# Loading w_down in two transfers of 1 MB a group instead of four of 512 KB

**Profiler page.** The page is one execution under the profiler, slowest core; times in us unless marked ns, Lnnn a source line. Parts: engine busy times, 40 slices in busy tenths (PEclk is TensorE's granted clock), DMA queues, the critical chain, the costliest instruction groups (busy, mean ns, idle before and its releaser), DMA issues.

```text
span 2710.6 us, 50301 instructions
## 1 busy us (share of the span) xinstructions
PE 2651.4 (98%) x20814; PEld 2534.1 (93%) x20814; DVE 1770.5 (65%) x2261; ACT 1099.5 (41%) x1411; POOL 650.9 (24%) x320
## 2 busy tenths in 40 slices
PE   9999999999999999999999999999999999999997
PEld 7999998777999988779999999999999999999997
DVE  4686944766522343432287878888788887888786
ACT  5312124535322211222234545555455454555555
POOL 1545434676444322334400000000000000000000
PEclk9999999999999999999999999999999999999998
DMA  6743445565533556543337877777887777777762
GB/s 188 143 105 101 106 121 172 148 192 160 182 93 93 159 192 202 187 134 118 114 115 192 213 194 210 207 201 207 219 248 193 205 200 196 198 190 214 200 172 89
DMA packets 522264, 458.68 MB, mean 169 GB/s; under 512 B 34633, under 2 KB 455343, under 8 KB 520111
## 3 DMA queue, kind: packets, MB, share of 16 engines
q1 hardware_dynamic: 442680, 338.53, 42.6%
q10 hardware_dynamic: 67739, 72.86, 8.8%
q0 software_dynamic: 11648, 44.50, 8.4%
HBM read 357.78 MB, written 83.66 MB: 163 GB/s over the span
## 4 chain that ended last, share of the span: by engine, by line
PE 76%; issue 7%; DVE 6%; POOL 4%; DMA 4%; ACT 2%; SPq 1%; POOLq 0%; ACTq 0%; DVEq 0%
PE lin L1812 30%; PE aux L2381 17%; PE lin L2416 11%; PE aux L2416 8%; PE lin L2381 3%; POOL wlo L1029 3%; DMA xbl<-hidd 2%; POOL wlo L987 2%; PE aux L2134 1%; PE aux L2089 1%; DVE turn L2494 1%; DVE wlo L3238 1%; PE lin L2029 1%; DMA raw<-in_w_in 1%; PE aux L2080 1%
## 5 line engine op out<-in xcount | busy, mean ns | idle before, releaser
L987 POOL TENSOR_TENSOR wlo<-raw,whi 128x1024 fp32r<-128x1024 f32 x176 | 432.5, 2461 | 659.2 <-ACT whi L1078 465.1
L1078 ACT ACTIVATE whi<-raw 128x1024 fp32r<-128x1024 f32 x140 | 147.6, 1058 | 448.5 <-PE lin L1812 313.0
L2416 PE MATMUL lin<-xbh,whi 128*128 128x260 f32 x1024 | 291.9, 285 | 16.5 <-issue 12.9
L2416 PE MATMUL lin<-xbl,whi 128*128 128x260 f32 x1024 | 291.3, 284 | 0.0
L2416 PE MATMUL lin<-xbh,wlo 128*128 128x260 f32 x1024 | 291.2, 284 | 0.0
L1812 PE MATMUL lin<-xh,whi 128*128 128x260 f32 x896 | 257.3, 287 | 0.0
L1812 PE MATMUL lin<-xl,whi 128*128 128x260 f32 x896 | 254.6, 284 | 0.0
L1812 PE MATMUL lin<-xh,wlo 128*128 128x260 f32 x896 | 254.3, 284 | 0.0
L3238 DVE TENSOR_TENSOR wlo<-raw,whi 128x1024 fp32r<-128x1024 f32 x176 | 214.8, 1221 | 31.3 <-ACT whi L1587 31.2
L1587 ACT ACTIVATE whi<-sums 128x1024 fp32r<-128x1024 f32 x166 | 175.1, 1055 | 147.7 <-DVE sums L3261 124.6
L1587 ACT ACTIVATE whi<-raw 128x1024 fp32r<-128x1024 f32 x176 | 185.7, 1055 | 89.2 <-PE aux L2381 78.2
(11 more groups left out here) (509 smaller groups left out, 8191.1 us busy)
## 6 DMA issues: line engine op xcount, KB each, us to landing
raw<-in_w_up SPq DMA_DIRECT2D x128, 512.0 KB, 5.0
raw<-in_w_down SPq DMA_DIRECT2D x64, 512.0 KB, 4.9
odd<-in_w_down SPq DMA_DIRECT2D x64, 512.0 KB, 4.0
raw<-in_w_in SPq DMA_DIRECT2D x60, 512.0 KB, 3.8
xbl<-hidd SPq DMA_DIRECT2D x56, 520.0 KB, 11.0
hscr<-cbuf POOLq DMA_DIRECT2D x28, 1040.0 KB, 13.1
hidd<-st ACTq DMA_DIRECT2D x32, 780.0 KB, 8.4
raw<-in_w_out SPq DMA_DIRECT2D x32, 512.0 KB, 3.9
```

Of the source, the lines that this page charges most:

```text
L987: pool.tensor_tensor(wlo[:, slot, :], raw[:, slot % 2, :], whi[:, slot, :].bitcast(F32), ALU.subtract).then_inc(s.w_lo, 1)
L1078: act.activation(whi[:, slot, :], raw[:, slot % 2, :], ACT.Copy).then_inc(s.w_hi, 1)
L2416: mm = pe.matmul(down_bank(G, o)[:, pr, :], w, m[:, kk, :], start=(first and kk == 0 and part == 0), stop=(last and kk == 3 and part == 2) ...
```

**Old kernel.**

| what | value |
|---|---|
| time, median of 3 runs | 2715.56 us (2714.91 to 2715.73) |
| profiled execution: its time, its span | 2713.25 us, 2710.6 us |
| busy shares over the span | PE 98%, PEld 93%, DVE 65%, ACT 41%, POOL 24% |
| products with w_down, PE line L2416, first to last start | 2014.4 to 2682.9 us |
| 2100 to 2600 us: DMA | 198 GB/s, 63429 packets |
| 1994 to 2014 us: DMA | 290 GB/s, busy share 0.90 |
| landing of a 512 KB load of w_down, median | raw 4.9 us, odd 4.0 us |
| landing of a hidden block (520 KB), an accumulating store (1040 KB) | 11.0 us, 13.1 us |
| split of one operand, 128 x 1024 | ACT 1055 ns, DVE 1221 ns |

**Task.**

```python
xm = rmsnorm(h, p['norm_mlp_g'])
h = h + jnp.square(jax.nn.relu(xm @ p['w_up'])) @ p['w_down']
...
y_prompt = rmsnorm(hp, final_norm_g)
```

**Patch.** Each group is loaded in two transfers, one for the even and one for the odd row tiles, with all 512 columns: rows of 2 KB where the four transfers had rows of 1 KB. The even tiles go to the first buffer of a pair and the odd ones to the second. The blocks are no longer contiguous in a partition; they are read as views of 4 runs of 256 values with a stride of 512, by the splits and by the sums. A transfer waits until both blocks that it overwrites are free, and a block's reader waits for the whole transfer. The order of issue: the first load of group `G + 2`, the hidden blocks, the second load.

```diff
-        ODD4 = (odd01[:, 0, :], odd01[:, 1, :], odd23[:, 0, :], odd23[:, 1, :])
-        odd_in, ODD_IN = (s.mem_in, s.glu_in, s.x_in0b, s.x_in2), (32, 32, 48, 48)
+        odd_in, ODD_IN = (s.mem_in, s.glu_in), (32, 32)
+
+        def rows_of(t):
+            return t.rearrange("p a n -> p (a n)").rearrange("p (k n) -> p k n", n=512)
+
+        def by_rows(t):
+            return t.rearrange("p (k n) -> p k n", n=256)
+
+        DOWN_ROWS = ((rows_of(raw[:]), rows_of(raw2[:])), (rows_of(odd01[:]), rows_of(odd23[:])))
...
-        DOWN_RAW = (RAW4, ODD4)
+        def down_raw(G):
+            r0, r1 = DOWN_ROWS[G % 2]
+            return r0[:, :, 0:256], r1[:, :, 256:512], r0[:, :, 256:512], r1[:, :, 0:256]
...
-        def down_in(G, r):
+        def down_in(G, j):
             if G % 2:
-                return odd_in[r], ODD_IN[r] + 16 * (G // 2 + 1)
-            return raw4_in[r], ARRIVED[r] + 16 * (N_QUAD + G // 2 + 1)
+                return odd_in[j], ODD_IN[j] + 16 * (G // 2 + 1)
+            return raw4_in[2 * j], ARRIVED[2 * j] + 16 * (N_QUAD + G // 2 + 1)
...
-            def load_down(G, r):
-
-                i, j = ((0, 0), (1, 1), (1, 0), (0, 1))[r]
+            def load_down(G, j):
+
                 if G == 0:
-                    sp.wait_ge(*((s.s1_add, 16 * N_QUAD) if r == 1 else (s.s_sum, 2 * KF + 3 * (N_QUAD - 1) + (2, 0, 2, 3)[r])))
-                    sp.wait_ge(s.w_lo, up_n(N_QUAD - 1, (0, 1, 3, 5)[r]) + 1)
+                    sp.wait_ge(s.s1_add, 16 * N_QUAD)
+                    sp.wait_ge(s.s_sum, SUMS - 1 + j)
+                    sp.wait_ge(s.w_lo, up_n(N_QUAD - 1, (1, 5)[j]) + 1)
                 elif G == 1:
                     sp.wait_ge(s.pe_unit, up_n(N_QUAD - 1, 1) + 1)
                 else:
-                    sp.wait_ge(s.s_sum, SUMS + 4 * (G - 2) + (3, 1, 3, 4)[r])
-                    sp.wait_ge(s.w_lo, down_n(G - 2, (0, 6, 3, 1)[r]) + 1)
+                    sp.wait_ge(s.s_sum, SUMS + 4 * (G - 2) + (3, 4)[j])
+                    for o in ((0, 3), (1, 6))[j]:
+                        sp.wait_ge(s.w_lo, down_n(G - 2, o) + 1)
                 p, g = G // GROUPS, G % GROUPS
-                sp.dma_start(DOWN_RAW[G % 2][r].rearrange("p (k n) -> p k n", n=256),
-                             kp(io["w_down"])[:, KF * p + j:KF * p + KF:2, 512 * g + 256 * i:512 * g + 256 * i + 256]
-                             ).then_inc(down_in(G, r)[0], 16)
+                sp.dma_start(DOWN_ROWS[G % 2][j], kp(io["w_down"])[:, KF * p + j:KF * p + KF:2, 512 * g:512 * g + 512]
+                             ).then_inc(down_in(G, j)[0], 16)
...
-            load_down(0, 1)
             load_down(0, 0)
             load_block(0, 2)
             load_block(0, 3)
-            load_down(0, 2)
             load_down(1, 0)
             load_block(0, 4)
-            load_down(0, 3)
-            load_down(1, 2)
+            load_down(0, 1)
             load_down(1, 1)
-            load_down(1, 3)
             load_block(0, 5)
             load_block(0, 6)
             for G in range(N_GROUP):
                 p, g = G // GROUPS, G % GROUPS
                 if G + 2 < N_GROUP:
                     load_down(G + 2, 0)
-                    load_down(G + 2, 2)
                 if p + 1 < N_CHUNK:
                     for k in ((0, 1, 2), (3, 4), (5, 6), ())[g]:
                         load_block(p + 1, k)
                 if G + 2 < N_GROUP:
-                    load_down(G + 2, 3)
                     load_down(G + 2, 1)
...
-                high(down_n(G, o), down_source(G, o))
+                n = down_n(G, o)
+                act.wait_ge(s.pe_unit, n - 3)
+                act.activation(by_rows(whi[:, n % 4, :]), down_source(G, o), ACT.Copy).then_inc(s.w_hi, 1)
...
-                low(down_n(G, o), down_source(G, o))
+                n = down_n(G, o)
+                v.wait_ge(s.w_hi, n + 1)
+                v.tensor_tensor(by_rows(wlo[:, n % 4, :]), down_source(G, o), by_rows(whi[:, n % 4, :].bitcast(F32)),
+                                ALU.subtract).then_inc(s.w_lo, 1)
...
-                d11, d22, d21, d12 = DOWN_RAW[G % 2]
+                d11, d22, d21, d12 = down_raw(G)
+                first, second = by_rows(S1), by_rows(S2)
                 if k == 1:
+                    v.wait_ge(*down_in(G, 0))
                     v.wait_ge(*down_in(G, 1))
-                    v.wait_ge(*down_in(G, 2))
```

More of the change, by code:

```diff
@@ L657, in down_source @@
         def down_source(G, o):
-            d11, d22, d21, d12 = DOWN_RAW[G % 2]
-            return (d11, d12, S2, d21, S1, S2, d22)[o]
+            d11, d22, d21, d12 = down_raw(G)
+            return (d11, d12, by_rows(S2), d21, by_rows(S1), by_rows(S2), d22)[o]
         def down_bank(G, o):
             return (BANK_X[G % 2], BANK_W, BANK_X[G % 2], BANK_Y, BANK_X[G % 2], BANK_X[G % 2], BANK_Y)[o]
-        def down_in(G, r):
+        def down_in(G, j):
             if G % 2:
-                return odd_in[r], ODD_IN[r] + 16 * (G // 2 + 1)
-            return raw4_in[r], ARRIVED[r] + 16 * (N_QUAD + G // 2 + 1)
+                return odd_in[j], ODD_IN[j] + 16 * (G // 2 + 1)
+            return raw4_in[2 * j], ARRIVED[2 * j] + 16 * (N_QUAD + G // 2 + 1)
         def copied_n(G, e):
@@ L1604, in hi_down @@
                 if o in (0, 1, 6):
-                    act.wait_ge(*down_in(G, {0: 0, 1: 3, 6: 1}[o]))
+                    act.wait_ge(*down_in(G, {0: 0, 1: 1, 6: 1}[o]))
                 else:
                     act.wait_ge(s.s_sum, SUMS + 4 * G + {2: 2, 3: 3, 4: 1, 5: 4}[o])
-                high(down_n(G, o), down_source(G, o))
+                n = down_n(G, o)
+                act.wait_ge(s.pe_unit, n - 3)
+                act.activation(by_rows(whi[:, n % 4, :]), down_source(G, o), ACT.Copy).then_inc(s.w_hi, 1)
             def squared(buf, count):
@@ L3263, in down_sum @@
             def down_sum(G, k):
-                d11, d22, d21, d12 = DOWN_RAW[G % 2]
+                d11, d22, d21, d12 = down_raw(G)
+                first, second = by_rows(S1), by_rows(S2)
                 if k == 1:
+                    v.wait_ge(*down_in(G, 0))
                     v.wait_ge(*down_in(G, 1))
-                    v.wait_ge(*down_in(G, 2))
                     v.wait_ge(s.w_lo, (down_n(G - 1, 4) if G else up_n(N_QUAD - 2, 4)) + 1)
-                    v.tensor_tensor(S1, d21, d22, ALU.add).then_inc(s.s_sum, 1)
+                    v.tensor_tensor(first, d21, d22, ALU.add).then_inc(s.s_sum, 1)
                 if k == 2:
-                    v.wait_ge(*down_in(G, 0))
                     v.wait_ge(s.s_sum, SUMS + 4 * G + 1)
                     v.wait_ge(s.w_lo, (down_n(G - 1, 5) if G else up_n(N_QUAD - 1, 6)) + 1)
-                    v.tensor_tensor(S2, S1, d11, ALU.subtract).then_inc(s.s_sum, 1)
+                    v.tensor_tensor(second, first, d11, ALU.subtract).then_inc(s.s_sum, 1)
                 if k == 3:
@@ L3278, in down_sum @@
                 if k == 4:
-                    v.wait_ge(*down_in(G, 3))
                     v.wait_ge(s.w_lo, down_n(G, 2) + 1)
-                    v.tensor_tensor(S2, d12, S2, ALU.subtract).then_inc(s.s_sum, 1)
+                    v.tensor_tensor(second, d12, second, ALU.subtract).then_inc(s.s_sum, 1)
             def even(Q):
```

**Predicted.** The prediction took TensorE's matmuls to bound the w_down stretch (about 2014 to 2683 us). About 7 us at six chunk boundaries and 1 us at the stretch's start gave +8 us: 2723 us, range 2708 to 2732 us.

**Effect.** Slower: a run takes 0.83% more time than it did.

The changed kernel takes 2735.34 us (median of 5 runs, 2730.16 to 2741.64) against 2715.56 us before: a ratio of 1.0083 with a 95% interval of 1.0070 to 1.0096. It is slower by 19.8 us. The profiled execution took 2735.45 us, with a span of 2733.7 us.

What follows compares the result with a forecast made beforehand.

Steps and rivals of the forecast that it cites:

- the matmuls bound this stretch: About 2014 to 2683 us: TensorE runs the w_down products back to back, 7 of about 2.9 us per group.
- TensorE's gaps without a named releaser: In the w_down products TensorE loses 12.9 us in 8 gaps, mostly through ScalarE's 32.1 us in 6 hidden-block waits.
- the term for the extra half megabyte: At 6 chunk boundaries, 0.5 MB more just ahead of the first hidden block costs 1.2 us each, about 7 us.
- The 1 us given to the start of the stretch: At the start of the w_down products, the second product's block comes in a 1 MB load behind another: 1 us added.
- The strided views: Views of the w_down blocks keep their 1024 elements and were given no cost.
- The forecast's strongest case for the other side: Rows of 2 KB raise DMA's rate, hidden blocks land 2 us sooner, 6 gaps close: 2704 us; chance of faster 0.22.

**Why the prediction was right in kind and too small in size.**

The forecast was 2723 us, in a range of 2708 to 2732 us; the kernel took 2735.34 us against 2715.56 before, a ratio of 1.0083 (1.0070 to 1.0096).

The main cause: the change ties the load of the first weight block (512 KB) to the later of two conditions, so that it goes out some 4 us later, right ahead of the hidden blocks of the next chunk in the same DMA queue. At each of six chunk starts the first of these blocks then lands after 12.1 us in place of 10.2 (means of six; one of those before is taken from its issue to the end of ScalarE's wait). ScalarE waits for it in program order, and TensorE waits for the weight split behind. Behind each such gap TensorE also runs most of a product at half its clock. The kernel before with nothing changed but that the load of this weight block in each group waits for the later condition took 2742.12 us against 2714.59; the changed kernel with only this block sent early again took 2712.41 us, no different from before within the noise.

- The forecast said that the matmuls bound this stretch and that longer rows and fewer issues gain nothing by themselves. That held as far as it was tested: with the 1 MB odd transfers and the strided views kept and the early load put back, the ratio was 0.9991 (0.9977 to 1.0005).
- It put most of TensorE's gaps without a named releaser down to ScalarE's waits for a hidden block. That held: with the blocks issued ahead of the weights, TensorE was busy for all of the 500 us from 2100 to 2600 us and the changed kernel took 2699.01 us.
- The step that failed first is the term for the extra half megabyte, 1.2 us a chunk start or 7 us in all. It was worked out from 290 GB/s, a rate that the DMA had in another stretch, which gave 1.8 us, less a guess of 0.6 us for the longer rows. TensorE's six gaps grew by 11.6 us in all, 1.9 each, and the landing by as much. The rate is what was off. While a first block was on its way the DMA moved 211 to 223 GB/s in the kernel before, and 0.52 MB at 217 GB/s takes 2.4 us. In the run with nothing changed but the late load, with rows of 1 KB, the landing grew by 2.45 us. The change's single transfer gave back 0.5 us of that, near the guess of 0.6, though no run shows that its longer rows did it.
- The step that failed next was missing: the clock. The forecast took the product behind a gap as unchanged. Two of six such products ran over 4.3 us before and all six after, at granted clocks of 0.50 to 0.68. A product took 3.11 to 3.13 us behind a gap at the full clock and 2.87 us without a gap. The longer products added 7.7 us, 1.3 a chunk start.
- The 1 us given to the start of the stretch, where the second product's block now comes in a 1 MB load behind another, was about right. ScalarE waited 2.1 us for weights there. The second group began 3.5 us later in the trace after than in the one before; 2.1 us of that were already there at the last load of `w_up`, ahead of the change, and 1.4 us remain.
- The strided views cost nothing, as assumed (means between 2100 and 2600 us): a split of a strided block took ScalarE 1052 ns (1051 before) and VectorE 1223 ns (1223 before).

The sum with the measured sizes is 11.6 + 7.7 + 1.4 = 20.7 us. All three come from one trace of each kernel, in which the stretch grew by 20.8 us; the medians differ by 19.8 us. The Trainium skill's page "TensorE: Matmul & The Clock Gate", What's actually happening, gives half the full clock, 1.2 GHz, as the default state, and says that activity releases it; the 0.50 to 0.53 over two of the products behind a gap agrees with that level.

The forecast's strongest case for the other side was that longer rows let the blocks land some 2 us sooner, the gaps close, and the time falls to 2704 us. It did not happen. Two late loads with rows of 1 KB left the first block at 12.65 us, one with rows of 2 KB at 12.13, against 10.2 before: half a microsecond in return for half a megabyte that cost 2.45. Whether that half comes from the rows is open, since the number of transfers changed with them, and during these landings the DMA moved 249 to 262 GB/s with the shorter rows and 232 to 249 with the longer.

**What to carry to other kernels.**

Merging two loads ties both to the later of their conditions, and all bytes of the merged load then stand in front of whatever the same queue issues next: look at what that is, and whether anything waits for its landing with no slack. Price such bytes at the rate of the very stretch, with its other traffic, and add what TensorE's clock takes after each gap, from products that the trace shows behind gaps. A load that a program-ordered engine waits for early belongs ahead of one that is needed later: that order alone took the changed kernel from 2735.34 to 2699.01 us here.

**What the runs showed of the hardware.**

- A short gap can cost more than its own length. Behind gaps of 1.4 to 1.6 us no product of the kernel before ran at the lower clock (3.11 to 3.13 us); behind two of 2.0 and 2.3 us it took 4.55 and 4.45, and behind one of 2.7 us 3.11, at a granted clock of 1.00. So the length of the gap alone does not tell it, and what does is open. In the changed kernel all six gaps, of 3.5 to 4.5 us, were followed by a slow product.
- The clock need not fall during the gap. Behind the gap of 2.0 us it was still 1.00 in the product's first microsecond (2282.79 to 2283.80 us) and 0.50 from 2284.80 us on, with TensorE at work; behind the gap of 4.5 us it was 0.50 from the product's start at 2208.56 us.
- Half a megabyte more just ahead in the queue delayed the transfer behind it by 1.9 us (12.1 in place of 10.2), while the DMA was busy for 0.91 to 0.97 of the time. The Trainium skill's page "DMA: Bandwidth & Descriptors", Queues, rings and completion order, says that each DMA engine consumes a queue's descriptors in ring order; the delay of the block behind the larger transfer agrees with that.
- A transfer of 1 MB takes SyncE as long to issue (0.37 us) as one of 512 KB with half-long rows (0.37 us). Both have as many rows; that this is the reason was not tested.
